# Decode-sample units of an HGRN2 layer in a phase of their own with three sets of scratch

**Profiler page.** How to read it: one execution, slowest core, us unless ns; L and a number is a source line. 1 busy time by engine, 2 the same in 40 slices (tenths; PEclk the granted TensorE clock), 3 DMA queues, 4 the chain that set the end, 5 groups by cost and what they waited for, 6 DMA issues and landing times.

```text
span 2346.7 us, 31012 instructions; the slowest of 8 cores (2338.3 to 2346.7 us)
## 1 busy us (share of the span) xinstructions
PE 1453.8 (62%) x9942; PEld 834.8 (36%) x10076; DVE 769.2 (33%) x1614; ACT 985.6 (42%) x1606; POOL 875.7 (37%) x817
## 2 busy tenths in 40 slices
PE   4776777757887656476767675222224878866337
PEld 3444444423333333244444443111112434433213
DVE  1444444433111332234444444221223321123203
ACT  2766666622333431156666666232332223334202
POOL 3454444434442223335444444222222444322316
PEclk7988889878898767789899887555556989977669
DMA  6442222121650013434322223645454136200041
GB/s 137 73 73 37 44 47 37 19 54 47 106 91 18 1 26 74 134 78 75 64 50 39 39 40 75 159 113 158 120 149 135 50 63 118 50 1 0 14 80 77
DMA packets 38495, 162.35 MB, mean 69 GB/s; under 512 B 4928, under 2 KB 6976, under 8 KB 31936
## 3 DMA queue, kind: packets, MB, share of 16 engines
q0 software_dynamic: 17120, 94.01, 23.3%
q1 hardware_dynamic: 21216, 66.36, 8.4%
HBM read 227.34 MB, written 27.00 MB: 108 GB/s over the span
## 4 chain that ended last, share of the span: by engine, by line
PE 32%; DMA 18%; DVE 17%; ACT 13%; issue 11%; POOL 8%; DVEq 1%; ACTq 0%; POOLq 0%; SPq 0%
PE PS L27 31%; DVE ARENA L441 8%; DMA sso<-ARENA 6%; DMA ARENA<-s 3%; POOL ARENA L713 3%; DMA WH<-wuz 3%; DVE ARENA L369 2%; DMA WBIG<-wob 2%; DVE ARENA L445 2%; ACT ARENA L367 2%; ACT L367 2%; ACT ARENA L506 2%; DVE ARENA L466 2%; POOL ARENA L383 1%; ACT ARENA L481 1%
## 5 line engine op out<-in xcount | busy, mean ns | idle before, releaser
L27 PE MATMUL PS<-XT,WH 128*128 128x512 bf16 (+1 forms) x3168 | 604.8, 351 | 81.1 <-ACT ARENA L372 40.2
L27 PE MATMUL PS<-ARENA 64*128 64x128 bf16 (+6 forms) x2160 | 197.4, 246 | 478.7 <-DVE ARENA L466 209.3
L27 PEld LDWEIGHTS PS<-XT,WH 128*128 128x128 bf16 x3200 | 276.3, 102 | 400.4 <-issue 122.3
L27 PEld LDWEIGHTS PS<-ARENA 128*128 128x128 bf16 (+3 forms) x2160 | 127.3, 112 | 533.6 <-issue 517.0
L27 PE MATMUL PS<-WBIG,OT 128*128 128x512 bf16 (+1 forms) x1063 | 249.8, 395 | 99.2 <-DMA WBIG<-wob 86.9
L381 POOL TENSOR_TENSOR ARENA<-ARENA 128x512 bf16<-128x512 f32 (+1 forms) x80 | 86.3, 1078 | 601.3 <-ACT ARENA L375 408.3
L441 DVE SCALAR_TENSOR_TENSOR ARENA<-ARENA,PS 128x128 f32<-128x128 f32 x512 | 177.4, 347 | 64.3 <-DVE ARENA L441 13.0
L27 PEld LDWEIGHTS PS<-WBIG,OT 128*128 128x128 bf16 (+1 forms) x1088 | 110.8, 102 | 231.6 <-issue 116.2
L27 PE MATMUL PS<-WH,XT 128*128 128x128 bf16 (+1 forms) x2176 | 184.9, 260 | 0.0
L27 PEld LDWEIGHTS PS<-WH,XT 128*128 128x128 bf16 (+1 forms) x2176 | 173.3, 122 | 1.5 <-issue 0.2
L713 POOL TENSOR_TENSOR ARENA<-ARENA 128x2048 bf16<-128x2048 f32 (+1 forms) x17 | 69.0, 4057 | 240.3 <-ACT ARENA L506 221.5
(11 more groups left out here) (118 smaller groups left out, 2066.3 us busy)
## 6 DMA issues: line engine op xcount, KB each, us to landing
WH<-wia POOLq DMA_DIRECT2D x48, 1024.0 KB, 10.4
XIN<-xp SPq DMA_DIRECT2D x32, 512.0 KB, 4.2
WH<-wuz POOLq DMA_DIRECT2D x32, 512.0 KB, 6.0
ARENA<-s SPq DMA_DIRECT2D x32, 512.0 KB, 4.2
sso<-ARENA SPq DMA_DIRECT2D x32, 512.0 KB, 9.9
WBIG<-woa POOLq DMA_DIRECT2D x16, 512.0 KB, 8.3
WBIG<-wv POOLq DMA_DIRECT2D x16, 512.0 KB, 7.5
WBIG<-wob POOLq DMA_DIRECT2D x2, 4096.0 KB, 28.2
```

The source lines that it names most:

```text
L27: return t.matmul(out, lhsT=lhsT, rhs=rhs, start=start, stop=stop, skip_group_check=True)
```

**Starting point.**

- time, median of 2 runs: 2364.68 us (2348.51 to 2380.84)
- the profiled execution's own time: 2348.32 us
- its span, slowest of 8 cores: 2346.7 us
- TensorE matmul busy: 1453.8 us, 62%
- ScalarE busy: 985.6 us, 42%
- GpSimd busy: 875.7 us, 37%
- VectorE busy: 769.2 us, 33%
- share of the chain that ended last: stores of the sample states: 6%
- the same: loads of the sample states: 3%

**Reference program.**

```python
def hgrn2_branch(x, s0, w_in, lb, gnorm, w_out):
    q, f_logit, i_in, gate = split(x @ w_in, 4)          # per head: 128 columns of each
    q = silu(q)
    log_f = log(lb + (1 - lb) * sigmoid(f_logit))
    # per sample and head: S_t = diag(f_t) S_{t-1} + (1 - f_t) v_t^T ; o_t = S_t^T q_t
    o, s_new = hgrn2_recurrence(q, log_f, i_in, s0)      # s0, s_new: (sample, head, 128, 128) f32
    o = o * rsqrt(mean(o * o, -1) + 1e-5) * gnorm
    return (o * silu(gate)) @ w_out, s_new
```

**Patch.** The 16 sample units are taken out of the list of the prompt units. After the prompt units there is now a barrier of all engines and transfers, then a loop of 18 rounds for the samples alone, with the same order of steps, and then the barrier that was there before. In the new loop the scratch memory is carved anew into three whole sets of tiles, the state buffers among them, and unit i uses set i mod 3. The state load for unit i stands at the start of round i instead of its end. The first two heads' weights are loaded behind the new barrier; before, the first of them was loaded during the last prompt unit.

```diff
             units = [(h, bi) for h in range(H) for bi in range(2)]
-            if nblk == 3:
-                units += [(h, 2) for h in range(H)]
...
-                    if bi == 2 and h + 1 < H:
-                        cast_dma(WH[(h + 1) % 2], WH[(h + 1) % 2][:], wia[h + 1])
-                    if nblk == 3 and bi == 1 and h == H - 1:
-                        cast_dma(WH[0], WH[0][:], wia[0])
...
-                if i < len(units) and units[i][1] == 2:
-                    for hf in range(2):
-                        S0x = st["S0a"] if hf == 0 else st["S0c"]
-                        S.dma("sp", S0x[:, :], s0[units[i][0], :, hf * 1024:(hf + 1) * 1024], S0x, True)
             S.barrier()
+            if nblk == 3:
+                plan = []
+                for k in range(3):
+                    for nm in ("tz", "tq", "kn", "cum", "E1", "lf", "tg", "rs", "t1"):
+                        plan.append(("%s%d" % (nm, k), 64, F32, [128, 64]))
+                    for nm in ("A", "B", "KT", "Sc", "osq"):
+                        plan.append(("%s%d" % (nm, k), 32, BF16, [128, 64]))
+                    plan += [("V%d" % k, 64, BF16, [128, 128]), ("Ke%d" % k, 64, BF16, [128, 128]), ("gl%d" % k, 16, F32, [128, 16]),
+                             ("S0a%d" % k, 1024, F32, [128, 1024]), ("S0c%d" % k, 1024, F32, [128, 1024]),
+                             ("S0b%d" % k, 1024, BF16, [128, 2048]), ("VM%d" % k, 1024, BF16, [128, 2048])]
+                ars = carve(plan)
+                sets = [{k_[:-1]: v for k_, v in ars.items() if k_.endswith(str(k))} for k in range(3)]
+                gens = {}
+                cast_dma(WH[0], WH[0][:], wia[0])
+                cast_dma(WH[1], WH[1][:], wia[1])
+                for i in range(H + 2):
+                    if i < H:
+                        h = i
+                        if 1 <= h and h + 1 < H:
+                            cast_dma(WH[(h + 1) % 2], WH[(h + 1) % 2][:], wia[h + 1])
+                        sd = sets[i % 3]
+                        for hf in range(2):
+                            S0x = sd["S0a"] if hf == 0 else sd["S0c"]
+                            S.dma("sp", S0x[:, :], s0[h, :, hf * 1024:(hf + 1) * 1024], S0x, True)
+                        gens[i] = l0_unit(h, 2, WH[h % 2], sd, sd)
+                        step(gens[i])
+                    step(gens.get(i - 2))
+                    step(gens.get(i - 1))
+                    step(gens.get(i))
+                    step(gens.get(i - 2))
+                    step(gens.get(i - 1))
+                S.barrier()
```

**Effect.** Change in run time: -4.7%.

The kernel with the change takes 2244.51 us (median of 11 runs) beside 2360.26 us before (10 runs). The ratio is 0.9525, with a 95% interval of 0.9505 to 0.9546: about 112 us less, and faster. The forecast was 2235 us in a range of 2200 to 2285 us.

A forecast was written before the change was run, and what follows sets the result against it. The prediction took the one state buffer's store-then-load wait to set the 22.4 us sample round. At 12.5 us, 16 rounds save 158 us; less 12, 20 and 5 us, about 120 us off 2348 us: set at 2235 us, range 2200 to 2285.

The forecast's parts named there:

- The round after: Sample units: a round of 22.4 us falls to 12.5 us once store and load leave the path.
- the chain through the engines: Sample round: work through in-order engines, from one head's projections to the next's, claimed to total 11.0 us.
- the packing of transfers: Sample round: transfers will not pack perfectly and weights come later, so 12.5 us was taken over the 11.0 us chain.
- a second bound: Sample round: the transfers' own work, 0.51 of 22.4 us or 11.4 us, claimed as a bound close to the engines' 11.0 us.
- What was given back: New barrier and phase ends: 12 us draining, perhaps 20 us for first weights, 5 us for empty rounds; 37 us.
- the first weights: Start of the sample phase: first weights land in the open, 11.3 us alone, perhaps 20 us beside other loads.
- the first two terms: Before the first sample projections: prompt units draining alone, 12 us, and first weights landing in the open, perhaps 20 us.
- running dry: Before the new barrier: the last prompt units drain alone, put at 12 us.
- The third term: Both ends of the sample phase: empty rounds, put at a further 5 us.
- The feared stretching of a round to 19 us: Sample rounds: eight cores' simultaneous transfers leave 54 us saved, 37 given back, about 2331 us; chance 0.06 for within 2%.

**Why the prediction was right.**

**The main cause.** The kernel became 112 us faster because the load of a head's states no longer waits for the previous head's store out of the same buffer. Before, a store of 8.2 to 10.4 us and a load of 3.1 to 6.2 us stood in a row in the chain of waits, in thirteen rounds on each of cores 0 to 3. With one pair of state buffers put back into the changed kernel, and its load put back to the end of the round, the mean round returned from 13.38 to 22.96 us (22.95 before) and the time to 2383.74 us, above the 2354.46 us of the kernel before on that chip. With three pairs of state buffers alone, in the old order, the rounds were 13.62 us and the time 2222.01 us. So the buffers with their early load are the whole gain, and the separate phase, the barrier and the other tripled tiles together are a loss. The three pairs were not tried with the load left at the end of the round.

The weights seem to have made the old store so long. In the thirteen rounds the next head's weights, 1 MB, were asked for just before it; in the last rounds, when no weights are left to load, the stores in the chain took 2.6 to 4.8 us. One of each, from the chain of core 2 in the kernel before:

```profile
1744.24 8.79 DMA sso<-ARENA
...
1766.06 3.87 DMA sso<-ARENA
```

With the weight loads left out of the changed kernel, a store took 4.5 us in the median and not 12.0. What the rounds of the kernel before, with its one buffer, would take without the weight loads was not run.

**The round after.** The forecast put it at 12.5 us: 11.0 us for the chain through the engines, and the rest because transfers don't pack perfectly. Measured were 13.38 us. The chain was mis-sized: it is 12.66 us. The missing 1.7 us come from the first of two decays of the state on VectorE (a product of two tiles in SBUF), which took 3.63 us instead of 1.22; 0.6 of these 2.4 us would have passed in waiting for ScalarE anyway. In the old rounds the states came late, when GpSimd had long finished its masked product of 3.60 us (v spread over the samples, also from tiles in SBUF); with the states there in time, the decay starts 1.04 us into the product. VectorE then ends 1.07 us after GpSimd, which is nearly the length of one undisturbed decay: it all but stands still until the product is done. With 13 of 16 products left out, a decay took 1.22 us and the shortest rounds fell to 10.88 us, the 11.0 of the forecast's chain. So the 1.5 us that the forecast added for the packing of transfers stood in for the slowed decay, 1.7 us, which it did not foresee; late transfers added 0.7 us more.

The Trainium skill, page "SBUF — State Buffer", section "Who interferes with whom", has this as a rule: a VectorE instruction with two inputs in SBUF contends with a GpSimd instruction that reads SBUF. In its section "Summary: rules for kernel authors" that page of the Trainium skill adds that of the two the second one to issue blocks fully until the first finishes. This trace agrees (3.63 us beside the product, 1.23 us without it). The section "Who interferes with whom" of the Trainium skill also says that a VectorE instruction with at most one SBUF input, outside the two-port modes, doesn't contend. The trace agrees here too: the addition that has its other input in PSUM took 1.22 us at 1592.21 us, and the GpSimd product that started inside it at 1592.39 us took 0.32 us, as long as one of its size beside an idle VectorE.

**The transfers.** The forecast took their work per round, 0.51 of 22.4 us or 11.4 us, for a second bound. It is one, at 0.93 of 13.38 us or 12.4 us: with weight loads left out, the mean round was 12.67 us, the engines' chain bare, so in the changed kernel waits for late transfers add 0.7 us to the mean round. And with the masked product left out, the chain at 10.9 us, the mean stayed at 13.78 us. The two limits lie about a microsecond apart, and taking one away shows the other. Whether the second is the work of the transfer engines, 0.93 busy, or the order in which stores and loads queue behind each other, was not separated.

**What was given back.** The forecast had 37 us: 12 us for the last prompt units, which run dry in front of the new barrier, 20 us for the first weights, which TensorE must now wait for, and 5 us for the rounds at both ends with fewer than three units in flight. The distance from the last prompt projections to the first sample projections grew by 39 us (15.9 to 54.9), where the first two terms are 32. Their split was wrong. On core 2 it grew from 17.0 to 52.6 us: the weights were asked for 41.0 us after the last prompt projections began, and the sample projections followed 11.6 us after that. So running dry costs 24 us there where 12 were put, and the first weights 11.6 us where 20 were; that the two errors nearly cancel is luck. The 11.3 us that the forecast took for the weights alone was also no such time: it is the median of 13 loads that ran beside the transfers of states. The third term was about right. The first two rounds and the last stretch together saved 23.6 us, and three full rounds at the forecast's 9.9 us, less 5 us, would be 24.7.

**The sum.** The 13 middle rounds save 13 x 9.57 = 124 us, the first two 11 us, the last stretch 12.5 us; less 39 us this is 109 us, of 112 measured. The forecast had 158 less 37, which is 121: 5 us too much in the rounds and 7 us too little in what is given back. The feared stretching of a round to 19 us with all eight cores at their transfers did not come: on cores 0 to 3 the mean round was 12.94 to 13.75 us.

**What to carry to other kernels.**

Where a load and a store share a buffer, look in the chain of waits for store and load in a row; more buffers for that one tile, with the load put earlier, take both off the path (three here, with the load at the start of its round instead of the end; two were not tried). Look for idle tiles first: a new phase that makes room by a barrier pays for a drain and a refill, 39 us here, and two idle pairs of tiles beside the old pair, in the old order, gave a faster kernel, 2222 us. And when data comes earlier, list which instructions will now run side by side, since an engine's duration in the old rows holds for the old neighbours.

**What was not expected of the hardware.**

- A VectorE multiplication of two float32 tiles in SBUF (128x1024) takes 1.22 us alone and 3.63 us when it starts 1.04 us after a GpSimd product of 3.60 us; it finishes 1.07 us after that product. The addition of the same size with one input in PSUM and a 0.32 us GpSimd product inside it leave each other at 1.22 and 0.32 us.
- State loads of 512 KB took 4.0 us in the median to land in the kernel before, with the transfers 0.51 busy, 6.7 us in the changed kernel without weight loads, at 0.58, and 13.5 us in the changed kernel, at 0.93, with 20.39 us for one of them. How much of that is the busy share, and how much the queue they share with the stores, was not separated.
